# An encoder layer on eight cores: attention accumulators evicted by PSUM bank, sums formed in the SBUF accumulator

### What does this kernel compute?

```python
q, k, v, u = split(h @ W_in)              # rotary q and k, 8 heads of 64
for window, dil in ((128, 1), (512, 4), (2048, 16)):
    pos = qpos[:, None] + arange(-half, half + 1, dil)[None, :]
    sc = einsum('bqhd,bqhnd->bhqn', q, k[pos]) * 64 ** -0.5     # invalid positions masked
    m = max(sc); p = exp(sc - m); den = sum(p)
    outs.append((p / den) @ v[pos]); lses.append(m + log(den))
attn = sum(softmax(lses) * outs)          # merged by the softmax denominators
ssm  = bidirectional state-space scan over u, then GLU
x = x + g1 * ([RMSNorm(attn) | RMSNorm(ssm)] @ W_o)
x = x + g2 * SwiGLU(RMSNorm(x) * (1 + sc2) + sh2)
y = RMSNorm(x)
```

### What does the change do?

It does four things. A dilation-16 unit is evicted in two halves by bank, after its second and its fourth group, by VectorE for head 0 and ScalarE for head 1. The units of dilations 1 and 4 are no longer copied to accsb: VectorE adds each bank of each head to acc16 in place, bank 0 at the unit's end, bank 1 after the mask product of the next group, and the stores read acc16. The value products wait for bank 0 at a unit's first group and for bank 1 at its third. Where a new pair of heads first writes acc16, VectorE and ScalarE wait for all stores of the pair before.

```diff
@@ -927,8 +927,7 @@
         s_pvB = sem("s_pvB")
         s_evA = sem("s_evA")
         s_evB = sem("s_evB")
-        s_addB = sem("s_addB")
-        s_ao = [sem(f"s_ao{i}") for i in range(2)]
+        s_ao = sem("s_ao")
         psc = ExitStack()
         Gx = sb("Gx", [128, 129, 2, 32], F32, psc)
         Sall = sb("Sall", [128, 3, 2, 32], F32, psc)
@@ -955,7 +954,6 @@
             srow = sb("srow", [128, 1024], F32, pb)
             wat = [sb(f"wat{i}", [128, 1024], F32, pb) for i in range(2)]
             acc16 = sb("acc16", [65, 2, SEG], F32, pb)
-            accsb = [sb(f"accsb{i}", [65, 2, 1024], F32, pb) for i in range(2)]
             acc_ps = ps("ps_acc", [128, 2, 1024], F32, pb)
             s_ps = [ps(f"ps_s{i}", [128, 2, 512], F32, pb) for i in range(2)]
 
@@ -995,7 +993,6 @@
                 v_s, v0 + (HALO - 256) * 130, [[4 * 130, 128], [512 * 130, 9], [1, 520]])).then_inc(s_va[i], 16)
 
         def sp_b(e):
-            n_ao = [0, 0]
             for p in range(4):
                 if p == 3:
                     e.wait_ge(s_pvB, NG * 3)
@@ -1018,20 +1015,18 @@
                 for u in range(4):
                     un = 4 * p + u
                     c0 = u * 1024
-                    e.wait_ge(s_evA, 8 * p + 4 + u + 1)
-                    e.wait_ge(s_addB, un + 1)
+                    e.wait_ge(s_evA, 2 * (8 * p + 4 + u + 1))
+                    e.wait_ge(s_evB, 2 * (8 * p + 4 + u + 1))
                     for h in range(2):
-                        e.dma_start(out=attn_s.ap()[2 * p + h, :, c0:c0 + 1024], in_=accsb[un % 2][0:64, h, :]).then_inc(s_ao[un % 2], 16)
+                        e.dma_start(out=attn_s.ap()[2 * p + h, :, c0:c0 + 1024], in_=acc16[0:64, h, c0:c0 + 1024]).then_inc(s_ao, 16)
                         e.dma_start(out=den_s.ap()[2 * p + h:2 * p + h + 1, c0:c0 + 1024],
-                                    in_=accsb[un % 2][64:65, h, :]).then_inc(s_ao[un % 2], 16)
-                        n_ao[un % 2] += 32
+                                    in_=acc16[64:65, h, c0:c0 + 1024]).then_inc(s_ao, 16)
                 if p + 2 < 4:
                     i = p % 2
                     e.wait_ge(s_pvB, NG * (p + 1))
                     sp_b_kq(e, p + 2)
                     sp_b_v(e, p + 2)
-            for i in range(2):
-                e.wait_ge(s_ao[i], n_ao[i])
+            e.wait_ge(s_ao, 1024)
 
         def pool_b(e):
             e.dma_start(out=maskT[:], in_=consts.ap()[:, 640:1152]).then_inc(s_mask, 16)
@@ -1065,8 +1060,8 @@
                         started = set()
                     e.wait_ge(s_pm, m + 1)
                     for h in range(2):
-                        if gi == 0 and un > 0:
-                            e.wait_ge(s_evA if h == 0 else s_evB, un)
+                        if gi in (0, 2) and un > 0:
+                            e.wait_ge(s_evA if h == 0 else s_evB, 2 * un - 1 + gi // 2)
                         for chunk, cols_, o_ap, bank in pv_pieces(kind, d, r, b0, h):
                             i = e.matmul(out=o_ap, lhsT=varr[d][p % 2][:, chunk, r, 65 * h:65 * h + 65], rhs=pT[m % 3][:, h, cols_],
                                          start=(h, bank) not in started, stop=False, skip_group_check=True)
@@ -1095,18 +1090,25 @@
                 if n >= LOOK:
                     m = n - LOOK
                     p, (kind, u, gi, ng, d, r, b0) = seq[m]
-                    if gi == ng - 1:
+                    if kind == "d16" and gi % 2 == 1:
                         e.wait_ge(s_pvB, m + 1)
-                        if kind == "d16":
-                            if p and u == 0:
-                                e.wait_ge(s_addB, 4 * p)
-                            e.activation(out=acc16[:, 1, :].rearrange("p (q r) -> p r q", r=16)[:, 4 * u:4 * u + 4, :],
-                                         in_=acc_ps[0:65, 1, :].rearrange("p (r q) -> p r q", q=256), func=AF.Copy).then_inc(s_evB, 1)
-                        else:
-                            un = 4 * p + u
-                            if un >= 2:
-                                e.wait_ge(s_ao[un % 2], 64 * (un // 2))
-                            e.activation(out=accsb[un % 2][:, 1, :], in_=acc_ps[0:65, 1, :], func=AF.Copy).then_inc(s_evB, 1)
+                        if p and u == 0 and gi == 1:
+                            e.wait_ge(s_ao, 256 * p)
+                        ev16(e, e.activation, 1, u, gi // 2, func=AF.Copy).then_inc(s_evB, 1)
+
+        def ev16(e, op, h, u, bank, **kw):
+            r0 = 4 * u + 2 * bank
+            return op(out=acc16[:, h, :].rearrange("p (q r) -> p r q", r=16)[:, r0:r0 + 2, :],
+                      in_=acc_ps[0:65, h, bank * 512:(bank + 1) * 512].rearrange("p (r q) -> p r q", q=256), **kw)
+
+        def dve_b_ev14(e, p, u, bank):
+            c0 = u * 1024 + bank * 512
+            if u == 0 and bank == 0:
+                e.wait_ge(s_evA, 2 * (8 * p + 4))
+                e.wait_ge(s_evB, 2 * (8 * p + 4))
+            for h in range(2):
+                e.tensor_tensor(out=acc16[:, h, c0:c0 + 512], in0=acc_ps[0:65, h, bank * 512:(bank + 1) * 512],
+                                in1=acc16[:, h, c0:c0 + 512], op=ALU.add).then_inc(s_evA if h == 0 else s_evB, 1)
 
         def dve_b(e):
             seq = [(p, g) for p in range(4) for g in GROUPS]
@@ -1123,26 +1125,20 @@
                         e.wait_ge(s_wal[k % 2], 16 * (k // 2 + 1))
                         e.scalar_tensor_tensor(out=wat[k % 2][:], in0=wat[k % 2][:], scalar=1.0, in1=srow[:], op0=ALU.mult,
                                                op1=ALU.mult, accum_out=macc[:, k:k + 1]).then_inc(s_mw, 1)
+                if n > LOOK and seq[n - LOOK - 1][1][0] == "d14" and seq[n - LOOK - 1][1][2] == 7:
+                    dve_b_ev14(e, seq[n - LOOK - 1][0], seq[n - LOOK - 1][1][1], 1)
                 if n >= LOOK:
                     m = n - LOOK
                     p, (kind, u, gi, ng, d, r, b0) = seq[m]
-                    if gi == ng - 1:
+                    if kind == "d16" and gi % 2 == 1:
                         e.wait_ge(s_pvA, m + 1)
-                        if kind == "d16":
-                            e.tensor_copy(out=acc16[:, 0, :].rearrange("p (q r) -> p r q", r=16)[:, 4 * u:4 * u + 4, :],
-                                          in_=acc_ps[0:65, 0, :].rearrange("p (r q) -> p r q", q=256)).then_inc(s_evA, 1)
-                        else:
-                            un = 4 * p + u
-                            if un >= 2:
-                                e.wait_ge(s_ao[un % 2], 64 * (un // 2))
-                            c0 = u * 1024
-                            if u == 0:
-                                e.wait_ge(s_evA, 8 * p + 4)
-                            e.tensor_tensor(out=accsb[un % 2][:, 0, :], in0=acc_ps[0:65, 0, :], in1=acc16[:, 0, c0:c0 + 1024],
-                                            op=ALU.add).then_inc(s_evA, 1)
-                            e.wait_ge(s_evB, 8 * p + 4 + u + 1)
-                            e.tensor_tensor(out=accsb[un % 2][:, 1, :], in0=accsb[un % 2][:, 1, :], in1=acc16[:, 1, c0:c0 + 1024],
-                                            op=ALU.add).then_inc(s_addB, 1)
+                        if p and u == 0 and gi == 1:
+                            e.wait_ge(s_ao, 256 * p)
+                        ev16(e, e.tensor_copy, 0, u, gi // 2).then_inc(s_evA, 1)
+                    if kind == "d14" and gi == 7:
+                        e.wait_ge(s_pvB, m + 1)
+                        dve_b_ev14(e, p, u, 0)
+            dve_b_ev14(e, 3, 3, 1)
             e.wait_ge(s_mw, 32)
             e.tensor_tensor(out=modc[:, 16:48], in0=macc[:], in1=cols[:, C_BADA + 16:C_BADA + 48],
                             op=ALU.add).then_inc(s_dv0, 1)
```

### Where does the old version spend its time?

The page is one execution under the profiler, slowest core; times in us unless marked ns, Lnnn a source line. Parts: engine busy times, 40 slices in busy tenths (PEclk is TensorE's granted clock), DMA queues, the critical chain, the costliest instruction groups (busy, mean ns, idle before and its releaser), DMA issues.

```text
span 2563.9 us, 38673 instructions; the slowest of 8 cores (2521.9 to 2563.9 us)
## 1 busy us (share of the span) xinstructions
PE 2155.0 (84%) x12010; PEld 1074.7 (42%) x12190; DVE 1188.0 (46%) x1990; ACT 1093.5 (43%) x1403; POOL 939.2 (37%) x1279
## 2 busy tenths in 40 slices
PE   0588898999936768788838599999999999999996
PEld 0344444444412334444526234444444444444443
DVE  6433236677734646656547342433343434334221
ACT  2466663333303456656645343424243333334311
POOL 2366931111415478887635311212121121212101
PEclk9999998999977858767769799999999999999998
DMA  8688899999997666787475855453626272715150
GB/s 234 220 272 281 274 281 136 141 147 148 142 127 219 213 176 160 156 188 146 78 202 169 171 145 124 156 140 133 164 99 194 80 201 74 207 58 173 58 164 33
DMA packets 235397, 415.82 MB, mean 162 GB/s; under 512 B 94848, under 2 KB 138912, under 8 KB 225216
## 3 DMA queue, kind: packets, MB, share of 16 engines
q1 hardware_dynamic: 164544, 312.08, 43.5%
q0 software_dynamic: 65312, 84.24, 19.8%
q10 hardware_dynamic: 5344, 17.01, 2.2%
HBM read 352.77 MB, written 90.08 MB: 173 GB/s over the span
## 4 chain that ended last, share of the span: by engine, by line
PE 69%; DMA 12%; DVE 6%; issue 5%; ACT 4%; SPq 3%; POOL 0%; ACTq 0%; DVEq 0%; POOLq 0%
PE ps_h L1763 24%; PE ps_h L1786 12%; PE pj_ps L734 10%; PE ps_acc L1071 5%; DMA Us<-uo 5%; PE ps_fr L1743 4%; PE ps_s L1054 4%; PE pj_ps L731 3%; DMA g_s<-ysb 2%; DMA v_s<-vo 2%; PE gr_ps L692 2%; ACT pT L1092 1%; PE ps_fr L1731 1%; PE ps_fr L1722 1%; DVE acc L1132 1%
## 5 line engine op out<-in xcount | busy, mean ns | idle before, releaser
L1763 PE MATMUL ps_h<-h2T,w 128*128 128x512 bf16 x2212 | 500.9, 381 | 7.4 <-ACT h2T L1864 4.7
L1688 POOL TENSOR_TENSOR sacc<-sacc,sqr 128x512 f32<-128x512 f32 x160 | 202.7, 1267 | 794.8 <-ACT sqr L1805 785.9
L1763 PEld LDWEIGHTS ps_h<-h2T,w 128*128 128x128 bf16 x2256 | 221.1, 98 | 282.4 <-issue 22.2
L1980 DVE TENSOR_TENSOR actT<-ps_h,silu 128x512 bf16<-128x512 f32 x176 | 121.7, 691 | 403.2 <-PE ps_h L1763 261.7
L1786 PE MATMUL ps_h<-actT,w_b 128*128 128x512 bf16 x1379 | 303.7, 379 | 1.5
L1883 ACT ACTIVATE silu<-ps_h 128x512 f32<-128x512 f32 x176 | 104.8, 595 | 375.3 <-PE ps_h L1763 350.3
L1092 ACT ACTIVATE pT<-ps_s 128x1024 bf16<-128x1024 f32 x192 | 196.7, 1026 | 141.4 <-PE ps_s L1054 139.6
L734 PE MATMUL pj_ps<-xn,win_b 128*128 128x512 bf16 x1055 | 246.0, 381 | 5.8 <-issue 4.2
L1071 PE MATMUL ps_acc<-pT,vd 128*65 128x128 bf16 (+1 forms) x1280 | 186.9, 315 | 75.6 <-DVE acc L1132 38.8
L1117 DVE TENSOR_TENSOR pT<-pT,maskT 128x1024 bf16<-128x1024 bf16 x192 | 139.7, 729 | 149.9 <-ACT pT L1092 132.7
L1786 PEld LDWEIGHTS ps_h<-actT,w_b 128*128 128x128 bf16 x1408 | 137.7, 98 | 166.2
(11 more groups left out here) (228 smaller groups left out, 3319.8 us busy)
## 6 DMA issues: line engine op xcount, KB each, us to landing
xt<-xothT SPq DMA_DIRECT2D x24, 2048.0 KB, 13.1
w<-w1b SPq DMA_DIRECT2D x141, 256.0 KB, 3.1
w<-w3b SPq DMA_DIRECT2D x141, 256.0 KB, 3.8
xt<-xaT SPq DMA_DIRECT2D x12, 2048.0 KB, 15.6
Uc<-Us SPq DMA_DIRECT2D x64, 256.0 KB, 6.3
wat<-waT ACTq DMA_DIRECT2D x32, 512.0 KB, 4.6
xq<-xres POOLq DMA_DIRECT2D x8, 2048.0 KB, 9.2
y_out<-xq POOLq DMA_DIRECT2D x32, 512.0 KB, 6.1
```

Of the source, the lines that this page charges most:

```text
L1688: e.tensor_tensor(out=sacc[i % 2][:], in0=sacc[i % 2][:], in1=sqr[g % 2][:], op=ALU.add).then_inc(s_add, 1)
L1763: i = e.matmul(out=h_bank(tt, 2 * j + wi)[:], lhsT=w13[k % NW][:, wi, kc, :], rhs=h2T[:, kc, :], start=(kc == 0), stop=(kc == 7))
L1980: e.tensor_tensor(out=actT[:, j, :], in0=h_bank(tt, 2 * j + 1)[:], in1=silu[k % 2][:], op=ALU.mult).then_inc(s_act, 1)
```

### How long did it take before?

| | us |
|---|---|
| median of 3 runs | 2552.26 (2536.36 to 2556.31) |
| the profiled execution | 2565.41 |
| its span on the slowest core | 2563.9 (all cores 2521.9 to 2563.9) |
| TensorE busy in the span | 2155.0 (84%) |
| VectorE busy | 1188.0 (46%) |
| ScalarE busy | 1093.5 (43%) |
| GpSimd busy | 939.2 (37%) |

### What happened to the run time?

Run time went down by 0.92%.

The kernel takes 2532.8 us (median of 20 runs) against 2558.15 us before (20 runs on the same chips): ratio 0.9908, 95% interval 0.9888 to 0.9928, some 23 us less. The four slowest runs before and the two slowest after, each over 7% longer than the rest, are left out of the ratio but not of the medians, which differ by 25 us.

The account below looks back on a forecast made before the run. TensorE sets attention's pace; its path shortens by 38.8 + 10 - 9, about 40 us, but GpSimd's scan then ends last and caps the barrier's move at 21 us. Taking 20 us off 2552 gives 2532 us, range 2515 to 2547.

Parts of the forecast that it names:

- All 38.8 us behind the dilation-16 evictions go: Attention: TensorE writes the other bank while one half is evicted, so nearly all 38.8 us of its 16 waits go.
- 10 of the 31.9 us behind the sums go: Unit's end in attention: TensorE waits an estimated 0.6 us per head for half an add; 10 of 31.9 us go.
- The waits for the stores cost 9 us: Changes of head pair: the first eviction into acc16 waits for the previous pair's stores, 3 us three times, 9 us added.
- The barrier can move by 21 us at most: End of attention stage: GpSimd was idle only 21.26 us before the barrier, so the barrier moves by 21 us at most.
- The scan isn't shortened by the change: GpSimd's 127 dependent scan steps beside attention: the change doesn't shorten them, and TensorE's path then ends before the scan.
- The strongest way to the other side: Attention: squeezed VectorE work stretches GpSimd's steps, store waits cost 24 us; with the scan ending 25 us later, 2558 us.

### Why the prediction held in its sum and missed in three steps

The prediction was 2532 us, 20 us off, and the measured gain is some 23 us. The main cause it named was the one that acted: TensorE no longer waits for the dilation-16 evictions (38.8 us in 16 waits before, none after), and the gain is cut short by GpSimd's scan, which runs beside attention up to the same barrier. With the bank split alone the stretch from the first to the last value product fell from 374.4 to 334.7 us; with the sums in place alone it fell to 372.4. With the split alone and the scan cut to 64 steps the stage fell by 40.8 us; with the whole scan by 16.3. In the changed kernel GpSimd waits 2.0 us for the barrier on every core, against 27.0 us before (mean). The stage is 26.3 us shorter, the time 23 us. TensorE's gain is in the waits: between the first and the last value product its granted clock rose from 0.730 to 0.765, but its busy time fell by 3.4 us only (303.1 to 299.7, means of the cores).

That the number came out so close is partly luck: the cap of 21 us was one core's, and the scan kept its length because two effects of some 10 us each cancelled.

**All 38.8 us behind the dilation-16 evictions go.** Held: the bank split alone took 39.7 us off TensorE's stretch.

**10 of the 31.9 us behind the sums go.** Missed: 4 us went (27.5 us left). Two adds of 0.68 us in a row, the second awaited by head 1's products, last 1.35 us, more than the one add of 1.21 us that TensorE waited for before. The 10 us are about 0.6 us for each of the 16 units, an estimate that counts as if the adds of the two heads overlapped.

**The waits for the stores cost 9 us.** Nearly: ScalarE waited 15.3 us in three waits, of which 10.0 reached TensorE. With the first eviction of a pair two groups later (dilation-16 units evicted whole) 2.6 us were left of the 15.3. From the first to the last value product the whole change takes 10.8 us longer than the two parts taken alone would give (374.4 - 39.7 - 2.0 = 332.7 against 343.5), which agrees.

So TensorE's path shortened by 31 us, not 40. That hardly changed the time, as GpSimd's scan and no longer TensorE ended last.

**The barrier can move by 21 us at most.** Missed in size: that was one core's idle time. The eight cores of the same execution had 15.1 to 43.5 us, mean 27.0. Three of them had hardly any wait (about 1 us) at the weight casts that GpSimd issues inside the scan, the others 13.8 to 18.4 us, and those three had the longest idle times (37.6 to 43.5 us). The stage moved by 26.3 us.

**The scan isn't shortened by the change.** Missed as a mechanism, though its length came out alike (344.1 and 342.9 us). Two effects cancel. Attention squeezed into less time puts more of its VectorE work beside the scan: with the split alone it stretched to 352.7 us. And the change takes away 16 passes that add accsb to acc16 with both inputs in SBUF: with the sums in place alone the scan fell to 322.9 us. This is where the second half of the edit earns its time: not on TensorE's path (2 us, with ScalarE's freed copies), but in a scan 10 us shorter than with the split alone (352.7 to 342.9), and a stage 10 us shorter (365.8 to 355.8).

The durations of the scan's 504 operations between its first and last step show both effects without the waits at the casts. Their sum (mean of the cores) was 263.9 us before, 273.4 with the bank split alone, 251.1 with the sums in place alone and 261.1 with both. So the squeeze adds 9.5 or 10.0 us, and the sums in place take 12.8 or 12.3 off. The waits at the casts (10.0, 8.7, 1.1 and 11.1 us in that order) follow neither.

What such a pass does to the scan can be seen in the kernel before; timeline of VectorE and GpSimd at a unit's end (start us, us, engine, line):

```profile
1085.51 1.21 DVE L1141 TENSOR_TENSOR accsb<-ps_acc,acc 65x1024 f32<-65x1024 f32 x1
1085.91 0.32 POOL L1348 TENSOR_TENSOR Gx<-hP,Gx 128x64 f32<-128x64 f32 x1
1086.37 0.32 POOL L1343 TENSOR_TENSOR hP<-Gx,A 128x64 f32<-128x64 f32 x1
1086.64 1.21 DVE L1144 TENSOR_TENSOR accsb<-accsb,acc 65x1024 f32<-65x1024 f32 x1
1086.65 1.99 POOL L1344 TENSOR_TENSOR hQ<-Gx,A 128x64 f32<-128x64 f32 x1
...
1087.78 0.68 DVE L1117 TENSOR_TENSOR pT<-pT,maskT 128x1024 bf16<-128x1024 bf16 x1
1088.78 0.32 POOL L1346 TENSOR_TENSOR hP<-hP,hQ 128x64 f32<-128x64 f32 x1
```

Beside the add from PSUM (L1141) scan operations take 0.32 us. The one that starts with the add of two SBUF tiles (L1144) takes 1.99 us: it is let go only after that add and the mask product behind it. It is no single place: of the scan operations that began inside such a pass with 0.32 us or more of it left, all 89 on the eight cores lasted 1.46 us or longer. Given back to the changed kernel as an idle pass (two inputs in SBUF, 16 times), the scan grew by 16.3 us and the stage by 17.0. An idle pass of nearly the same length with one SBUF input (1.20 us against 1.29) cost half: 8.4 and 8.5 us. So about 8 us, the difference of the two, go to the second SBUF input, and the other 8 to busy time of VectorE as such, which delays mask products and lets them follow closely. Each pass was run once, and the scans of the eight cores don't overlap (357.1 to 361.9 us and 349.4 to 354.0). That the other half arises by mask products that follow the reduction is supported by the timelines, where 132 of the 210 scan operations that began inside it with 0.32 us left took 0.5 us or less and 78 were held, but no run took that effect away.

The change took no busy time from VectorE as a whole (1188.0 us before, 1189.1 after): the adds from PSUM fill what the third pass left. What it took away is the second SBUF input. So the 12 us that the sums in place take off the scan's operations are to be set beside the 8 us of that input, and where the other 4 come from is open.

The Trainium skill, "SBUF — State Buffer", section "Who interferes with whom", says that a VectorE instruction with two SBUF inputs contends with a GpSimd instruction that reads SBUF, that the shared ports are an exclusive lock, and that a tensor_reduce never contends. The trace agrees: 1.99 us in place of 0.32 beside the add of two tiles, and 0.32 us inside the reduction where no mask product follows soon. A kernel can still lose 8 us to sixteen such reductions by what runs right behind them.

**The strongest way to the other side** (a scan stretched by 25 us) was the right mechanism at a third of its size: with the bank split alone the squeeze stretched the scan by 8.6 us, and the freed passes took it back.

### What carries over to other kernels?

Where two engines run to one barrier, read the idle time of the second one on every core: it bounds what speeding up the first is worth, and it is not a constant. Then look at what the engine that you relieve shares with the one that will end last: here summing from PSUM in place of 16 sums of two SBUF tiles made a GpSimd chain 10 us shorter, though TensorE gained only 2 us from it. And judge parts of an edit by the length of the stage on each core when totals scatter by more than the parts are worth.

### What did the runs show of the hardware?

- Evicting a dilation-16 unit in two halves of 65x512 takes VectorE 2 x 1.02 us where one copy of 65x1024 took 1.87; ScalarE 2 x 1.06 against 1.94. The second start costs about 0.2 us, and the 38.8 us that TensorE no longer waits pay for it.
- A GpSimd operation can be held by a VectorE instruction that the trace shows as starting later. With an idle reduction added to the changed kernel, a scan operation began at 1140.86 us inside the reduction. At its usual 0.32 us it would have ended at 1141.18, before the mask product began at 1141.31, and yet it lasted until 1142.17.
- Of scan operations on the slowest core before, the 160 that met no VectorE instruction took 0.32 us on average and the 141 that began during a mask product 0.67 us (counted from the timeline). At the end of the changed kernel's stage, with attention over, a step of four took 1.66 us; over the whole scan it took 342.9 / 126, or 2.7 us, weight casts included.
